# Five gates and the output projection of a hybrid layer from native float32 products to three products of hi and lo, with GpSimd taking the differences

## The chip, the cores and the metric

The kernel runs on one core of a Trainium2 chip. The metric is the time of one execution on the device in microseconds (us), and the figure compared is the median of several runs.

## The reference

Two blocks work on 256 rows of width 1024 in float32. The first, in which the change lies, is a hybrid layer:

```python
h = rms_norm(x, g_mix)
u_ssm, q, k, v, qi, ki, wi, qm, gates = split(h @ w_in)      # gates: 3 x 1024 columns
y_ssm = s5_branch(u_ssm, ...)            # scan over 256 steps, gelu, y * sigmoid(y @ w_glu)
y_dsa = dsa_branch(q, k, v, qi, ki, wi, pos)   # index scores, top 64 keys, 8 heads of 64
y_mem = memory_branch(qm, km, vm)              # 4 heads of 128 over 256 memory rows
g_s, g_d, g_m = split(sigmoid(gates), 3)
merged = g_s * (y_ssm @ w_up_ssm) + g_d * (y_dsa @ w_up_dsa) + g_m * (y_mem @ w_up_mem)
x = x + merged @ w_out
x = x + hier_moe(rms_norm(x, g_ffn), ...)      # 32 experts, top 2 of a group
```

The second block, run for two layers, has two gated feed-forward parts, windowed attention, gated linear attention and projections of its own. The change leaves it alone.

## The kernel before

**Work and tiles.** The 256 rows are two tiles of 128 (t = 0, 1). A weight is streamed in units of 128 x 2048 elements (1 MB): four blocks of 128 rows by 512 columns. A panel of 512 columns over 1024 rows has two units (halves 0 and 1). SyncE (SP) issues the weight loads in one fixed order; every engine has its own program, and semaphores join them. The order on each engine is that of the program: an instruction that waits holds all behind it.

**Two ways to multiply.** In the first block a unit is multiplied as it lies in float32 (`raw_rows`, line 1018 inside it): a "native" product, one matmul instruction for each block of 128 rows and each t. The trace shows such a matmul as two records. In the second block a weight is split into `hi`, the value rounded to a shorter format by a ScalarE copy (line 1592), and `lo`, the difference raw - hi taken by VectorE (line 2065) or GpSimd (line 3041). A product is then three matmuls: hi x hi, hi x lo, lo x hi (`split_products`, lines 967 to 969, called by `rows_unit` and `rows_panel`).

**Buffers.** In the first block six raw units can be in the box at once (`pre_raw`: the three of `raw` and the three of `w_lo`); `pre_load` lets a unit in when the one six places earlier has been used (`unit_used`). The three `w_hi` buffers hold the gates' results (`gates1`) in this time. `W` is a large area that is reused stage by stage; the scan's sine and cosine tables lie where later the attention's `probs` and the experts' raw units are.

**The order around the change.** TensorE: the scan over 16 tiles with the pieces of the projections `km`, `vm`, `kvi`, `q`, `qm` between; gate 0; the glu product; gates 1 and 2; transposes `dqT` and `dkT` (line 1109; they wait for the events `dq` and `dk` of `heads`); the index scores `isc` (line 1095); gate 3; for t = 0 the scores S, gate 4, then, after the event `probs`, the transposes PT (line 1109) and the products O (line 1228); for t = 1 the same with gate 5; the memory attention with the two `up` products of the first branch; the other four `up` products; the transposes of the merged rows; the output projection `wo`; the routing and the experts.

VectorE: the scan (lines 2240 to 2253); line 2259; after the glu sigmoids line 2269; squares and sums for the head norms (2280, 2282); after ScalarE's roots the scaling (2287, 2290) and the rope (2298 to 2304) for q, k and the index heads; the copies to `kdup` (2331, 2333), which end the event `dk`; the scaling of `qm` and `km`; then for each t the index sum (2364 to 2369), eight rounds of MAX8 and MATCH_REPLACE8 (2373, 2375), and the mask (2377, 2379); the softmax (2393 to 2412); the merging of gates and `up` products (2436 to 2441).

ScalarE: evacuations with a scale (`copy_out`, line 1599); the sigmoids of the glu (1705), the roots (1606, 1608 and 1709, 1711) between the glu and the evacuation of gates 1 and 2; the transposed heads; relu (1728); gate 3; exponentials (1741); gates 4 and 5; the three sigmoids over `gates1` (1767); the copies of the transposed merged rows to `a_full` (1774).

GpSimd: its share of the scan (3049 to 3057), then nothing until four table loads after the first block's residual, then differences in the second block (3041).

```python
def gate(c):
    raw_rows(halves(("gate", c)), [("gate", c, t) for t in range(2)])
```

Of the kernel before, what the change touches and what calls it, by code (L numbers as in the profile page):

```python
# [48 lines left out]
PRE_RAW = 6  # L49
UNIT = 2048  # L50
# [10 lines left out]
           "rope_trig u_rows scanned rotated mixed gelu_in gelu evacuated heads heads_turned values "  # L61
# [59 lines left out]
def plan():  # L121
# [64 lines left out]
    mark("scanned", *range(SSM_TILES)); mark("rotated", *range(SSM_TILES)); mark("mixed", *range(SSM_TILES))  # L186
    mark("gelu_in", 0, 1); mark("gelu", 0, 1)
# [59 lines left out]
    turn("m", (0, 1, 2, 3), rows=True, gained=False, stats=False, split=False)  # L247
# [197 lines left out]
def bass_hybrid_moe_then_swa_gla(nc, A, out):  # L445
# [4 lines left out]
    with ExitStack() as ctx:  # L450
# [22 lines left out]
        gates1 = view_at("gates1", [P, NT, 6, 512], at_hi, F32)  # L473
# [3 lines left out]
        s_out = view_at("s_out", [P, 2, 2, SEQ], at_al, F32)  # L477
# [90 lines left out]
        qT = area(o + 6144, 4, SEQ)  # L568
        kT = area(o + 7168, 4, SEQ)
# [24 lines left out]
        moe_hi = [y_flat[1][:, 1024:1024 + UNIT]] + [w_hi[:, (PRE_UNITS + i) % SPLIT, :] for i in (2, 0, 1)]  # L594
# [77 lines left out]
        unit_used = semaphore("unit_used")  # L672
        pre_loaded = [semaphore(f"pre_loaded{i}") for i in range(PRE_RAW)]
# [22 lines left out]
        class Engine:  # L696
# [27 lines left out]
            def pre_view(self, name):  # L724

                nk, w = unit_shape[name]
                return pre_raw[self.pre_slot(name)][0][:, 0:nk * w].rearrange("p (k n) -> p k n", n=w)

# [126 lines left out]
        def _(sp):  # L855
# [30 lines left out]
            def load_expert(name, half, e, ahead=None):  # L886

                n0 = tiles.at[(name, half)][0]
                if ahead is None:
                    if n0 < 2:  # L890
                        sp.wait_ge(done["branch"], marks["branch"].number("ssm", {}) + 1)
                    else:
                        sp.wait_ge(unit_used, PRE_UNITS + 1 - PRE_RAW + n0 - 2)
                else:
                    sp.wait_ge(expert_used, E.expert_number((name, half)) + (ahead - (MOE_RAW - 1)))
                m = A[{"g": "w_gate", "u": "w_up", "d": "w_down"}[name[0]]][0]
                nk = UNIT // m.shape[2]
                rows = slice(half * nk * P, (half + 1) * nk * P)
                src = m[e, rows, :].rearrange("(p k) n -> p (k n)", k=nk)
                sp.dma_start(E.expert_raw((name, half))[0], src).then_inc(  # L900
                    expert_loaded[n0 % MOE_RAW], 16)
# [45 lines left out]
        def _(pe):  # L947
# [28 lines left out]
            def rows_unit(name, fills, dst, lhs, k0, first, final, fresh=None):  # L976

                hi, lo = unit(name)
                nk, w = unit_shape[name]
                for t in range(2):  # L980
                    if fresh:

                        pe.wait_ge(done["turned"], nth("turned", (fresh, k0 // 4, t)))
                    for k in range(nk):
                        m = split_products(dst[t][:, 0:w], lhs[0][:, k0 + k, t * P:t * P + P],
                                           lhs[1][:, k0 + k, t * P:t * P + P], hi[:, k, :], lo[:, k, :],
                                           first and k == 0, final and k == nk - 1 and t == 0, skip_group_check=True)
                    if final and t == 0:
                        fill(m, fills[0])
                m.then_inc(unit_used, 1)  # L990
                if final:
                    close(fills[1], dst[1])
# [199 lines left out]
            def gate(c):  # L1192
                raw_rows(halves(("gate", c)), [("gate", c, t) for t in range(2)])

            gate(0)
# [55 lines left out]
            for c in range(2):  # L1251
                raw_rows(halves(("wo", c)), [("wo", c, t) for t in range(2)], fresh="m")
# [318 lines left out]
        def _(act):  # L1571
# [21 lines left out]

            def copy_out(name, signal_event, dst, src=None, func=ACT.Copy, scale=1.0, signal="evacuated"):
                act.wait_ge(bank_filled[bank_of[name]], fills(name))
                p_ = psum(name)
                if src is not None:
                    p_ = src(p_)
                act.activation(dst, p_, func, scale=scale).then_inc(bank_freed[bank_of[name]], 1)
                act.wait_ge(bank_freed[bank_of[name]], fills(name))  # L1600
                if signal_event is not None:
                    act.sem_inc(done[signal], 1)
# [69 lines left out]
            for i, (n, dst, w) in enumerate((("km", km_sb, 512), ("vm", vm_sb, 512), ("kvi", kvi, 452), ("q", q_sb, 512),  # L1672
                                             ("qm", qm_sb, 512))):
                if i < 3:
                    tables(1 + i)
                for t in range(2):
                    copy_out((n, t), (n, t), dst[:, t, 0:w], lambda p_: p_[:, 0:w],
                             scale=r_of["mem" if n in ("km", "vm") else "x"][:, t:t + 1])
            act.wait_ge(done["rope_angle"], nth("rope_angle", 0))
# [12 lines left out]
            def gate(c):  # L1692
                for t in range(2):
                    copy_out(("gate", c, t), None, gates1[:, t, c, :], scale=r_of["x"][:, t:t + 1])

            for h in range(2):
# [5 lines left out]
            for h in range(2):  # L1702
# [4 lines left out]
                act.sem_inc(done["evacuated"], 1)  # L1707
            act.wait_ge(done["meansq"], nth("meansq", "heads1"))
# [48 lines left out]
            def with_gate(t, when):  # L1757
                if when == 1:
                    gate(4 + t)
# [10 lines left out]
            for hh in range(2):  # L1770
                for t in range(2):
                    name = ("mT", hh, t)
                    act.wait_ge(bank_filled[bank_of[name]], fills(name))
                    act.activation(a_full[:, 4 * hh:4 * hh + 4, t * P:t * P + P],
                                   psum(name).rearrange("p (k s) -> p k s", s=P), ACT.Copy).then_inc(bank_freed[bank_of[name]], 1)
                    act.wait_ge(bank_freed[bank_of[name]], fills(name))
                    act.sem_inc(done["turned"], 1)

            def expert_rounded(name, half, ahead=0, back=6):
# [3 lines left out]
                if n0 == 2:  # L1783
                    act.wait_ge(unit_used, E.unit_value(("vm", 1)) + 1)
                elif n0 < 4:
                    act.wait_ge(done["rows"], nth("rows", ("m", 1, 1)))
                else:
                    act.wait_ge(expert_used, E.expert_number(u) + (ahead + 1 - back))
# [269 lines left out]
        def _(dve):  # L2058
# [172 lines left out]
            for T in range(SSM_TILES):  # L2231
# [22 lines left out]
                dve.wait_ge(done["scanned"], nth("scanned", T))  # L2254
            for h in range(2):
# [172 lines left out]
            for i, br in enumerate(("ssm", "dsa", "mem")):  # L2428
                for c in range(2):
                    dve.wait_ge(done["gates"], nth("gates", br))  # L2430
                    for t in range(2):
# [6 lines left out]
                        else:  # L2438
# [6 lines left out]
                            else:  # L2445
                                ins.then_inc(vector_step, 1)
                                dve.wait_ge(vector_step, step.next())
            dve.wait_ge(tables_loaded, 16)
# [567 lines left out]
        def _(pool):  # L3016
# [42 lines left out]

            pool.wait_ge(done["residual"], nth("residual", ("wo", 1, 1)))  # L3060
# [100 lines left out]
```

## Time and profile before

| | |
|---|---|
| median of 3 runs | 2525.36 us (2524.77 to 2529.39) |
| the profiled execution, its own time | 2529.46 us |
| its span | 2527.5 us |
| mean granted clock of TensorE | 0.958 of full speed |
| TensorE busy | 92% of the span |
| VectorE busy | 59% |
| ScalarE busy | 46% |
| GpSimd busy | 17% |
| instructions | 29085 |

The profile is of one execution. The span runs from its first instruction to its last, and times in it count from its start. The engines are PE (TensorE matmul), PEld (TensorE weight load), DVE (VectorE), ACT (ScalarE), POOL (GpSimd) and SP (SyncE). An operation's time in it contains what it stands still for after its start. L12 is line 12 of the kernel.

### The profile page before, as it was taken

To read this page: it belongs to the slowest core of one execution; us is meant where nothing else is said; L and a number is where in the kernel's file an instruction comes from. 1 tells how busy PE (TensorE), PEld (TensorE's weight loads), DVE (VectorE), ACT (ScalarE), POOL (GpSimd) and SP (SyncE) were. 2 spreads that over 40 slices of the span, in tenths; PEclk is the share of its full clock that TensorE was granted. 3 is DMA by queue.
4 is the path that set the end of the run, shared out by engine and by line. 5 is a ranking of instruction groups with operands and counts; after the bars stand their busy time and mean duration, and the time that the engine had idled before them with its cause. 6 is when DMAs were issued, how large, how long until landed. Compare 5 with 4: busy or idle time off the path is not lost.

```text
span 2527.5 us, 29085 instructions
## 1 busy us (share of the span) xinstructions
PE 2315.9 (92%) x9901; PEld 1652.8 (65%) x9901; DVE 1484.9 (59%) x1501; ACT 1155.2 (46%) x1173; POOL 424.7 (17%) x151
## 2 busy tenths in 40 slices
PE   6899895999999999989988889999899988889997
PEld 4344544665665665658877766788688776667886
DVE  6948337888888888855545434455455464424554
ACT  4112414667667667643324546433343244464432
POOL 2640000000000000010005455400100053555000
PEclk8899997999999999999989899999999998999999
DMA  5233242899999999945543233555355332434652
GB/s 211 67 117 127 73 168 110 333 364 367 364 362 366 363 362 367 374 167 191 179 146 102 84 127 130 174 184 185 118 184 196 128 128 82 133 117 138 201 184 93
DMA packets 166450, 496.80 MB, mean 197 GB/s; under 512 B 10272, under 2 KB 21792, under 8 KB 136400
## 3 DMA queue, kind: packets, MB, share of 16 engines
q1 hardware_dynamic: 164528, 491.70, 54.9%
q10 hardware_dynamic: 1616, 3.24, 0.4%
q8 instruction: 57, 0.93, 0.1%
q0 software_dynamic: 208, 0.59, 0.1%
q14 instruction: 41, 0.34, 0.0%
HBM read 494.45 MB, written 1.05 MB: 196 GB/s over the span
## 4 chain that ended last, share of the span: by engine, by line
PE 63%; issue 14%; DVE 12%; POOL 6%; ACT 3%; DVEq 0%; DMA 0%; ACTq 0%; POOLq 0%
PE ps L967 11%; PE ps L968 11%; PE ps L969 11%; PE ps L1347 9%; POOL w_lo L3041 6%; PE ps L1328 5%; PE ps L1332 5%; PE ps L1018 4%; PE ps L1038 1%; PE ps L1316 1%; PE ps L1109 1%; PE ps L1385 1%; DVE W_r L2704 1%; ACT w_hi L1790 1%; PE ps L1364 1%
## 5 line engine op out<-in xcount | busy, mean ns | idle before, releaser
L3041 POOL TENSOR_TENSOR w_lo<-raw,w_hi 128x2048 fp32r<-128x2048 f32 x72 | 334.9, 4669 | 1599.7 <-ACT w_hi L1592 1404.5
L1592 ACT ACTIVATE w_hi<-raw 128x2048 fp32r<-128x2048 f32 (+1 forms) x204 | 379.0, 1866 | 459.2 <-PE ps L969 417.9
L967 PE MATMUL ps<-w_hi,a_hi 128*128 128x512 f32 (+1 forms) x1216 | 476.6, 392 | 54.6 <-POOL w_lo L3041 29.8
L968 PE MATMUL ps<-w_lo,a_hi 128*128 128x512 f32 (+1 forms) x1216 | 467.1, 384 | 0.0
L969 PE MATMUL ps<-w_hi,a_lo 128*128 128x512 f32 (+1 forms) x1216 | 465.1, 383 | 0.0
L2065 DVE TENSOR_TENSOR w_lo<-raw,w_hi 128x2048 fp32r<-128x2048 f32 (+1 forms) x132 | 293.1, 2227 | 264.8 <-ACT w_hi L1592 257.5
L967 PEld LDWEIGHTS ps<-w_hi,a_hi 128*128 128x128 f32 x1216 | 235.8, 194 | 105.7 <-POOL w_lo L3041 32.5
L969 PEld LDWEIGHTS ps<-w_hi,a_lo 128*128 128x128 f32 x1216 | 235.4, 194 | 44.5
L968 PEld LDWEIGHTS ps<-w_lo,a_hi 128*128 128x128 f32 x1216 | 236.3, 194 | 40.9
L1328 PE MATMUL ps<-w_hi,W_r 128*128 128x512 f32 x468 | 190.8, 408 | 5.4 <-DVE w_lo L2704 4.7
L967 PE MATMUL ps<-w_hi,y_hi 128*128 128x512 f32 x384 | 156.6, 408 | 18.4 <-DVEq L2530 18.4
L968 PE MATMUL ps<-w_lo,y_hi 128*128 128x512 f32 x384 | 153.7, 400 | 0.0
L969 PE MATMUL ps<-w_hi,y_lo 128*128 128x512 f32 x384 | 152.7, 398 | 0.0
L1328 PEld LDWEIGHTS ps<-w_hi,W_r 128*128 128x128 f32 x468 | 89.2, 191 | 55.2 <-issue 30.9
L2704 DVE TENSOR_TENSOR w_lo<-lo_f,w_hi 128x2048 fp32r<-128x2048 f32 x48 | 109.1, 2289 | 19.6 <-ACT w_hi L1790 15.7
L1820 ACT ACTIVATE xn<-ps 64x512 f32<-64x512 f32 x78 | 46.4, 595 | 141.1 <-PE ps L1332 140.3
L2704 DVE TENSOR_TENSOR raw_r<-raw,w_hi 128x2048 fp32r<-128x2048 f32 x40 | 90.9, 2290 | 22.8 <-ACT w_hi L1790 20.7
L1347 PE MATMUL ps<-lo_f,W 128*64 128x512 f32 x232 | 103.2, 594 | 0.0
L967 PEld LDWEIGHTS ps<-w_hi,y_hi 128*128 128x128 f32 x384 | 74.2, 193 | 36.0 <-issue 20.3
L1347 PE MATMUL ps<-raw,W 128*64 128x512 f32 x216 | 96.5, 596 | 0.0
L1332 PE MATMUL ps<-raw_r,W_r 128*128 128x512 f32 x240 | 94.9, 396 | 0.0
L1332 PE MATMUL ps<-w_lo,W_r 128*128 128x512 f32 x232 | 92.7, 399 | 0.0
(403 smaller groups left out, 3692.4 us busy)
## 6 DMA issues: line engine op xcount, KB each, us to landing
raw<-in_w_in SPq DMA_DIRECT2D x56, 1024.0 KB, 5.1
raw<-in_ffn_w_gate SPq DMA_DIRECT2D x44, 1024.0 KB, 5.1
raw<-in_ffn_w_up SPq DMA_DIRECT2D x44, 1024.0 KB, 5.1
raw<-in_ffn_w_down SPq DMA_DIRECT2D x40, 1024.0 KB, 5.0
raw<-in_w_up SPq DMA_DIRECT2D x30, 1024.0 KB, 7.9
raw<-in_w_gate SPq DMA_DIRECT2D x30, 1024.0 KB, 7.0
lo_f<-in_w_up SPq DMA_DIRECT2D x30, 1024.0 KB, 8.1
lo_f<-in_w_down SPq DMA_DIRECT2D x29, 1024.0 KB, 7.6
```

Source lines behind the costliest of these rows:

```text
L967: pe.matmul(dst, a_h, b_h, start=first, stop=False, **kw)
L968: pe.matmul(dst, a_h, b_l, start=False, stop=False, **kw)
L969: return pe.matmul(dst, a_l, b_h, start=False, stop=final, **kw)
L1018: m = pe.matmul(dst[t][:, 0:w], lhs[:, k0 + k, t * P:t * P + P], b[:, k, :], start=i == k == 0, stop=i == last and k == nk - 1 and t == 0, ...
L1328: m = pe.matmul(dst, a, hi[:, k * 512:k * 512 + 512], start=half == 0 and k == 0, stop=False, skip_group_check=True)
L1332: m = pe.matmul(dst, a, lo[:, k * 512:k * 512 + 512], start=False, stop=half == 1 and k == 3, skip_group_check=True)
L1347: m = pe.matmul(dst[c], hidT[:, 2 * half + r, :], w[:, r * D + c * 512:r * D + c * 512 + 512], start=half == 0 and r == 0, stop=half == 1 ...
L1592: act.activation(E.view(w_hi, name), E.view(raw, name), ACT.Copy).then_inc(hi_split, 1)
L1820: act.activation(dst[0:SLOTS], ps[SLOTS:P, b, :], ACT.Copy).then_inc(done["lower"], 1)
L2065: tt(E.view(w_lo, name), E.view(raw, name), E.view(w_hi, name).bitcast(F32), ALU.subtract)\
L2704: tt(E.expert_raw(u)[1], E.expert_raw(u)[0], E.expert_hi(u).bitcast(F32), ALU.subtract).then_inc(expert_lo, 1)
L3041: pool.tensor_tensor(E.view(w_lo, name), E.view(raw, name), E.view(w_hi, name).bitcast(F32), ALU.subtract)\
```

## The change

The gates 1 to 5 and the two panels of the output projection (14 units, the list `PRE_SPLIT`) are multiplied in three products of hi and lo; gate 0, the glu, the `up` products and all before stay native. The normed input gets a hi (`g_hi`, ScalarE, after `vm`) and a lo (`g_lo`, VectorE, after the scan), and the merged rows are split part by part by ScalarE and VectorE. Each of the 14 units gets its hi by a ScalarE copy and its lo by a GpSimd difference, written over the raw unit. There are three hi buffers, so a copy waits until the unit three places earlier has been used. The gates' results move out of `w_hi` into `W`, where they lie until the merged rows are done; so the loads of the first two expert units wait for these rows.

```diff
+PRE_SPLIT = [(n, kh) for n in [("gate", c) for c in range(1, 6)] + [("wo", c) for c in range(2)] for kh in range(2)]
...
-    turn("m", (0, 1, 2, 3), rows=True, gained=False, stats=False, split=False)
+    turn("m", (0, 1, 2, 3), rows=True, gained=False, stats=False)
...
-        gates1 = view_at("gates1", [P, NT, 6, 512], at_hi, F32)
...
-        s_out = view_at("s_out", [P, 2, 2, SEQ], at_al, F32)
+        s_out = view_at("s_out", [P, 2, 2, SEQ], at_yl + 4 * 2 * 4 * SEQ, F32)
+        g_hi, g_lo = y_lo[:, 0:2].rearrange("p a k s -> p (a k) s"), a_lo
...
-        qT = area(o + 6144, 4, SEQ)
-        kT = area(o + 7168, 4, SEQ)
+        gates1 = area(o, NT, 6, 512); o += 6144
+        qT = area(o, 4, SEQ); o += 1024
+        kT = area(o, 4, SEQ); o += 1024
...
+            def pre_halves(self, name):
+
+                nk, w = unit_shape[name]
+                hi, lo = w_hi[:, PRE_SPLIT.index(name) % SPLIT], pre_raw[self.pre_slot(name)][1]
+                return [v[:, 0:nk * w].rearrange("p (k n) -> p k n", n=w) for v in (hi, lo)]
...
                 if ahead is None:
                     if n0 < 2:
-                        sp.wait_ge(done["branch"], marks["branch"].number("ssm", {}) + 1)
+                        sp.wait_ge(done["rows"], marks["rows"].number(("m", 1, 1), {}) + 1)
...
             def rows_unit(name, fills, dst, lhs, k0, first, final, fresh=None):
 
-                hi, lo = unit(name)
+                if name in PRE_SPLIT:
+                    pe.wait_ge(pre_lo, PRE_SPLIT.index(name) + 1)
+                    hi, lo = E.pre_halves(name)
+                else:
+                    hi, lo = unit(name)
...
             def gate(c):
-                raw_rows(halves(("gate", c)), [("gate", c, t) for t in range(2)])
-
-            gate(0)
+                pe.wait_ge(done["gate_rows"], nth("gate_rows", "lo"))
+                rows_panel(halves(("gate", c)), [("gate", c, t) for t in range(2)], (g_hi, g_lo))
+
+            raw_rows(halves(("gate", 0)), [("gate", 0, t) for t in range(2)])
...
             for c in range(2):
-                raw_rows(halves(("wo", c)), [("wo", c, t) for t in range(2)], fresh="m")
+                rows_panel(halves(("wo", c)), [("wo", c, t) for t in range(2)], fresh="m")
...
+            def pre_hi_(name):
+
+                n0 = PRE_SPLIT.index(name)
+                if n0 >= SPLIT:
+                    act.wait_ge(unit_used, E.unit_value(PRE_SPLIT[n0 - SPLIT]) + 1)
+                act.wait_ge(pre_loaded[E.pre_slot(name)], units.at[name][0] // PRE_RAW * 16 + 16)
+                act.activation(E.pre_halves(name)[0], E.pre_view(name), ACT.Copy).then_inc(pre_hi, 1)
+
+            def pre_ahead(name, extra=1):
+                split_ahead(E, PRE_SPLIT, pre_hi_, name, extra)
...
+                if n == "vm":
+                    act.wait_ge(unit_used, E.unit_value(("vm", 1)) + 1)
+                    act.wait_ge(done["turned"], nth("turned", ("x", 1, 1)))
+                    act.activation(g_hi, a_full[:, :, :], ACT.Copy).then_inc(done["gate_rows"], 1)
+                    act.wait_ge(done["gate_rows"], nth("gate_rows", "hi"))
...
             def gate(c):
+                if c > 0:
+                    pre_ahead((("gate", c), 1), int(c < 5))
                 for t in range(2):
                     copy_out(("gate", c, t), None, gates1[:, t, c, :], scale=r_of["x"][:, t:t + 1])
 
+            pre_ahead((("gate", 1), 0), 1)
...
+            pre_ahead((("gate", 2), 0), 0)
             act.wait_ge(done["meansq"], nth("meansq", "heads1"))
...
             def with_gate(t, when):
-                if when == 1:
+                if when == 0:
+                    pre_ahead((("gate", 4 + t), 1), 1 - t)
+                else:
                     gate(4 + t)
...
+            pre_ahead((("wo", 1), 0), 0)
+            turned_hi("m")
+            pre_ahead((("wo", 1), 1), 0)
...
+            dve.wait_ge(done["gate_rows"], nth("gate_rows", "hi"))
+            tt(g_lo[:, :, :], a_full[:, :, :], g_hi.bitcast(F32), ALU.subtract).then_inc(done["gate_rows"], 1)
+            dve.wait_ge(done["gate_rows"], nth("gate_rows", "lo"))
...
+            turned("m")
             dve.wait_ge(tables_loaded, 16)
...
+            for i, name in enumerate(PRE_SPLIT):
+                pool.wait_ge(pre_hi, i + 1)
+                hi, lo_ = E.pre_halves(name)
+                pool.tensor_tensor(lo_, E.pre_view(name), hi.bitcast(F32), ALU.subtract).then_inc(pre_lo, 1)
+
             pool.wait_ge(done["residual"], nth("residual", ("wo", 1, 1)))
```

`split_ahead` emits the copies of the list up to the named unit and so many beyond it. The list counted from 1: gate 1 has splits 1 and 2, gate 2 has 3 and 4, gate 3 has 5 and 6, gate 4 has 7 and 8, gate 5 has 9 and 10, the output projection 11 to 14. In `turned("m")` VectorE takes, for each of four parts, the difference of the transposed rows in PSUM and their hi.

## Rows read from the trace of the kernel before

**Rows 1.** The page's part 1: busy time and share of each engine.

```profile
PE 2315.9 (92%) x9901; PEld 1652.8 (65%) x9901; DVE 1484.9 (59%) x1501; ACT 1155.2 (46%) x1173; POOL 424.7 (17%) x151
```

**Rows 2.** Busy time by stretch: us, each engine's busy us, clock, DMA.

```profile
190.00:250.00 60.00, 57.94 (x165) 28.02 (x166) 48.94 (x103) 17.56 (x25) 0.00 (x0) 1.00 0.38 123
250.00:300.00 50.00, 41.31 (x189) 27.69 (x188) 17.79 (x20) 19.53 (x48) 0.00 (x0) 0.93 0.25 84
```

**Rows 3.** TensorE in order of time: start, us, line, count, [idle before and releaser].

```profile
189.93 14.00 PE L1018 MATMUL ps<-lo_f,a_full 128*128 128x512 f32 x32
...
219.41 1.53 PE L1109 MATMUL ps<-C,W 128*128 128x128 f32 x12 [0.78 <-DVE W L2333]
...
262.50 3.67 PE L1109 MATMUL ps<-C,W 128*128 128x128 f32 x16 [6.18 <-DVE W L2412]
...
273.79 14.00 PE L1018 MATMUL ps<-raw,a_full 128*128 128x512 f32 x32
...
287.82 1.97 PE L1109 MATMUL ps<-C,W 128*128 128x128 f32 x16
...
353.12 7.03 PE L1018 MATMUL ps<-raw,a_full 128*128 128x512 f32 x16
...
381.06 1.97 PE L1109 MATMUL ps<-C,x_sb 128*128 128x128 f32 x16
```

**Rows 4.** VectorE in order of time, 160 to 360 us.

```profile
167.18 2.14 DVE L2259 SCALAR_TENSOR_TENSOR W<-W,C,ps 128x256 f32<-128x256 f32 x4 [13.49 <-PE ps L973]
192.73 1.23 DVE L2269 TENSOR_TENSOR y_full<-y_full,W 128x1024 f32<-128x1024 f32 x1 [23.41 <-ACTq L1707]
...
196.51 0.29 DVE L2280 TENSOR_TENSOR xn<-W 128x128 f32<-128x128 f32 x1
...
211.03 0.69 DVE L2300 TENSOR_TENSOR W<-W 128x512 f32<-128x512 f32 x1
...
212.49 1.23 DVE L2304 TENSOR_TENSOR W<-xn,W 128x1024 f32<-128x1024 f32 x1
...
219.13 0.23 DVE L2333 COPY W<-W 128x128 f32<-128x128 f32 x1
...
248.50 0.42 DVE L2377 SCALAR_TENSOR_TENSOR W<-W 128x256 f32<-128x256 f32 x1
...
260.15 2.29 DVE L2412 TENSOR_TENSOR W<-W,C 128x2048 f32<-128x2048 f32 x1
...
283.77 2.29 DVE L2412 TENSOR_TENSOR W<-W,C 128x2048 f32<-128x2048 f32 x1
...
351.88 0.69 DVE L2441 TENSOR_TENSOR xn<-xn,W 128x512 f32<-128x512 f32 x1
```

**Rows 5.** ScalarE in order of time: evacuation of gate 1, and the relus.

```profile
207.25 1.41 ACT L1599 ACTIVATE gates<-ps,C 128x512 f32<-128x512 f32 x2
...
223.71 2.74 ACT L1728 ACTIVATE W<-ps 128x512 f32<-128x512 f32 x4 [1.58 <-PE ps L1095]
```

**Rows 6.** TensorE in a later layer: first and last of 24 records of a unit.

```profile
1243.66 0.50 PE L967 MATMUL ps<-w_hi,a_hi 128*128 128x512 f32 x1
...
1249.05 0.39 PE L969 MATMUL ps<-w_hi,a_lo 128*128 128x512 f32 x1
```

**Rows 7.** The page's part 5: busy us, mean ns of one, idle before.

```profile
L1592 ACT ACTIVATE w_hi<-raw 128x2048 fp32r<-128x2048 f32 (+1 forms) x204 | 379.0, 1866 | 459.2 <-PE ps L969 417.9
```

**Rows 8.** GpSimd and VectorE in later layers, all engines in order of time.

```profile
1337.31 10.03 POOL L3041 TENSOR_TENSOR w_lo<-raw,w_hi 128x2048 fp32r<-128x2048 f32 x2 [222.35 <-ACT w_hi L1592]
...
1338.75 4.15 DVE L2280 TENSOR_TENSOR W<-W 128x1024 f32<-128x1024 f32 x1 [8.70 <-ACTq L1602]
...
1342.93 1.22 DVE L2282 TENSOR_REDUCE C<-W 128x16 f32<-128x1024 f32 x1
...
1521.89 4.51 POOL L3041 TENSOR_TENSOR w_lo<-raw,w_hi 128x2048 fp32r<-128x2048 f32 x1 [4.29 <-ACT w_hi L1592]
```

**Rows 9.** VectorE beside several queued GpSimd differences.

```profile
1357.07 5.35 DVE L2287 TENSOR_TENSOR W<-W,C 128x1024 f32<-128x1024 f32 x1 [5.54 <-ACT C L1608]
```

More of the change, by code:

```diff
@@ L60 @@
 SIGNALS = ("meansq rstd rows gained turned_hi turned ssm_act ssm_vec ssm_params ssm_weights trig angle rope_angle "
-           "rope_trig u_rows scanned rotated mixed gelu_in gelu evacuated heads heads_turned values "
+           "rope_trig u_rows scanned rotated mixed gate_rows gelu_in gelu evacuated heads heads_turned values "
            "relued maxed exped probs probs_turned branch gates residual route_in route silu hidden "
@@ L186, in plan @@
     mark("scanned", *range(SSM_TILES)); mark("rotated", *range(SSM_TILES)); mark("mixed", *range(SSM_TILES))
+    mark("gate_rows", "hi", "lo")
     mark("gelu_in", 0, 1); mark("gelu", 0, 1)
@@ L593, in bass_hybrid_moe_then_swa_gla @@
         y_flat = [b[:, :, :, :].rearrange("p a k s -> p (a k s)") for b in (y_hi, y_lo)]
-        moe_hi = [y_flat[1][:, 1024:1024 + UNIT]] + [w_hi[:, (PRE_UNITS + i) % SPLIT, :] for i in (2, 0, 1)]
+        moe_hi = [y_flat[1][:, 1024:1024 + UNIT]] + [w_hi[:, (len(PRE_SPLIT) + i) % SPLIT, :] for i in (2, 0, 1)]
         out_parts = y_flat[0][:, 0:D].rearrange("p (c n) -> p c n", c=2)
@@ L672, in bass_hybrid_moe_then_swa_gla @@
         unit_used = semaphore("unit_used")
+        pre_hi = semaphore("pre_hi")
+        pre_lo = semaphore("pre_lo")
         pre_loaded = [semaphore(f"pre_loaded{i}") for i in range(PRE_RAW)]
@@ L1769, in _ @@
             act.dma_start(iota, A["head_rows"][0:SEQ].partition_broadcast(P)).then_inc(tables_loaded, 16)
[L1770 to L1777, printed above, removed]
+            pre_ahead((("wo", 1), 0), 0)
+            turned_hi("m")
+            pre_ahead((("wo", 1), 1), 0)
             def expert_rounded(name, half, ahead=0, back=6):
@@ L1783, in expert_rounded @@
                 if n0 == 2:
-                    act.wait_ge(unit_used, E.unit_value(("vm", 1)) + 1)
+                    act.wait_ge(unit_used, E.unit_value((("gate", 5), 1)) + 1)
                 elif n0 < 4:
-                    act.wait_ge(done["rows"], nth("rows", ("m", 1, 1)))
+                    act.wait_ge(unit_used, PRE_UNITS - 2 + {0: 0, 1: 1, 3: 2}[n0])
                 else:
```

## The prediction

> **What bounds the kernel now.** I read the page's busy shares first: TensorE is busy 92% of the span, so a change that saves TensorE time looks like a sure gain [rows 1]. That is a mean over the span. The change sits between 165 and 381 us, so the second view was the busy time by stretch. From 190 to 250 us TensorE is full and VectorE has 49 of 60 us; from 250 to 300 us TensorE is busy for only 41 of 50 [rows 2]. The third view was TensorE's order of time: after gate 2 it waits at 219.41 for a VectorE copy (line 2333, the head pairs `kdup`), and at 262.50 it waits 6.18 us for line 2412 (the probabilities of t=0) [rows 3]. So two chains of VectorE end last in this stage, both set off by line 2269 at 192.73. One goes through the squares, ScalarE's roots and the rope to `dk` at 219.36; the other goes on through the two top-k searches to `probs` at 262.44 [rows 4, 5]. TensorE's gates 1 to 4 are filler beside them. Only gate 5 (from 273.79) and the output projection (353.12 to 381.06) are TensorE's own path [rows 3].
>
> **What TensorE saves.** A native panel is 32 records in 14.0 us (16 matmuls in two records each) [rows 3]. One unit in three products is 24 records and takes 5.6 us from 1243.66 to 1249.28 [rows 6], so a panel takes 11.1 us and saves 3.0 with its close. Seven panels are 21 us of TensorE work, about 0.8% of the span if all of it were on the path.
> - Gates 1 and 2: 6 us, worth nothing, as `dk` ends later than they do. Gates 3 and 4: 6 us, hidden below the top-k; TensorE already idles 6.18 us behind them.
> - Gate 5: it starts with the scores of t=1 done at 273.79, and the probabilities it must wait for are ready at 286.06 (line 2412, 283.77 plus 2.29), 12.3 us on. The next transposes start at 287.82 [rows 3, 4]. So 1.8 of its 3 us count.
> - Output projection: 27.9 us become four units of 5.6, 22.4: 5.5 us. Against it stands the split of the merged rows: `turned("m")` puts a ScalarE copy and a VectorE difference in front of each part where one ScalarE copy stood. The first difference can run when VectorE ends its last sum at 352.6 [rows 4], and takes about 0.7, so the products start near 353.3 and not 353.12: 0.2 us. Net 5.3.
>
> Gain on the path: 1.8 + 5.3 = 7.1 us.
>
> **What is added.** Fourteen copies of 128x2048 on ScalarE, 1.87 us each (26 us) [rows 7], and fourteen differences on GpSimd. One alone took 4.51 us, from 1521.89 [rows 8]. The copy `g_hi` follows `vm` near 101 us, where ScalarE is mostly idle. The difference `g_lo` (2.3 us) runs in VectorE's gap of 13.5 us that ends at 167.18 [rows 4]. The first two splits run while the rows of gate 0 do and push the gelu back by 1.3 us to about 172; its reader on TensorE ends as gate 1 starts, at 189.93 [rows 3], and takes 7 us, so it has some 10 us of slack. All three are free; if that cover were gone they would cost 1.9, 2.3 and 1.3 us.
>
> Each GpSimd difference reads SBUF beside VectorE's chain. What that costs stands in the later layers. A VectorE product of 128x1024 that takes 1.23 us alone took 4.15 when it started at 1338.75: the GpSimd operation from 1337.31 is over 4.5 us on, at 1341.8, and the product ended 1.1 us after that, at 1342.90. A reduction of 128x1024, with one input, took its normal 1.22 right beside the next GpSimd operation [rows 8]. With several differences queued, the same product took 5.35 us [rows 9]. So a VectorE operation with two SBUF inputs stands still until the running GpSimd operation ends, gets one turn, and the next GpSimd operation follows. The Trainium skill says this as a rule (SBUF — State Buffer, Who interferes with whom): a VectorE instruction with two SBUF inputs contends with a GpSimd one that reads SBUF, and the loser is blocked for the whole instruction. The trace agrees with 4.15 us against 1.23; by that rule the top-k's searches, with one input, stay untouched.
>
> The steps of the `dk` chain:
> - Split 3 of the list (gate 2, first half) is emitted after the glu sigmoids, whose end releases line 2269 at 192.73: ScalarE copies from 192.7 to 194.6. GpSimd waits out the product then running and holds the ports from 195.2 to 199.7. The small product due at 196.51 [rows 4] ends near 199.9: +3.1 us. The roots and line 2287 move from 207.26 to 210.35.
> - ScalarE evacuates gate 1 only after the roots (207.25 + 3.1), 1.41 us [rows 5], and then emits splits 4 and 5: copies ready at 213.65 and 215.5. GpSimd gets the ports when line 2298 ends (214.1) and holds them to 218.6. Line 2300 ends at 219.2, GpSimd holds to 223.7, line 2302 ends at 224.3 and line 2304 at 225.6, against 213.72 before [rows 4]: +8.8 more, +11.9 together. `dk` comes at 231.2.
> - TensorE reaches the second half of gate 2 near 206.6, and its low half is there at 218.6: a new wait of 12 us. It ends near 226 at the low clock, still before `dk`: hidden by VectorE's delay, and about 3 us if that delay is gone.
>
> The steps of the top-k chain, moved by 11.9:
> - Splits 6 and 7 follow ScalarE's last relu (226.45 before, about 239.5 now, with TensorE at the low clock). GpSimd runs from 241.4 to 250.4. Line 2377, due at 248.50 + 11.9, waits to 250.8: +1.9 at most, as only its two-input form is hit; I take 1.8. TensorE's gate 3 waits 1.7 us for its second half, hidden.
> - Splits 8 and 9 follow gate 3's evacuation; GpSimd from 254.0 to 263.0. The second line 2377, due at 262.2, waits 0.8.
> - Split 10 meets only reads of PSUM. The last four run while the up projections end. They can hold line 2441, but VectorE idles about 2 us of each 3.6 there, and by my count it has caught up before the merged rows are due: 0. Without that slack it would be up to 10 us.
>
> Price on the path: 11.9 + 1.8 + 0.8 = 14.5 us at `probs` of t=0.
>
> **What is moved and costs nothing.** The first two expert loads wait for the merged rows (about 352) and not for the first branch, and the expert loads queued behind them on SP go with them. The output projection's loads are ahead of them. Their first reader is ScalarE at 398, some 45 us later, and eight loads of 1 MB at 2.8 to 5 us each fit; without that cover it would be about 5 us. GpSimd's four table loads come after the residual as before. The places of `gates1` and `s_out` change no duration.
>
> **Sum.** +14.5 - 7.1 = +7.4 us. The profiled execution has a span of 2527.5 and a time of 2529.5, which is 4.1 above the median of 2525.4. The difference carries over: 2536.9 on its scale, 2532.8 on the median's. I forecast 2533.
>
> **Unknown prices.** Nothing shows MAX8 or MATCH_REPLACE8 beside a GpSimd difference. Nearest is the reduction, untouched [rows 8]: 0. At the other end, if they stood still like the product [rows 8, 9], splits 6 to 9 could cost up to 12 us in all. I take 0. Line 2369 of t=1 is due at 253.9 and GpSimd starts at 254.0: if the order turns, it costs 4.5 us; I leave it out of the sum and in the range.
>
> **Rivals.**
> - *The ports cost little* (VectorE gets its turn, or my times for the splits are off): `dk` stays near 219.4, but gate 2 still waits for the chain roots, evacuation, copy, difference, which ends at 207.25 + 1.41 + 1.87 + 4.5 = 215.0. Then 5.6 us at partly low clock: TensorE reaches the transposes near 222 and the top-k starts 2.6 us late. +2.6 - 7.1 = -4.5: 2521. It is decided by whether a VectorE product beside a difference keeps 1.2 us; [rows 8, 9] speak against it.
> - *Faster*: TensorE is the bound after all, as the 92% suggests, and the 21 us come out: 2505. It needs `dk` and `probs` not to be last. Against: both waits in [rows 3].
> - *More collisions*: line 2369, a second one in the first top-k, or the searches themselves: +4.5 to +12, 2537 to 2545. For: GpSimd is busy for about 20 of the 35 us there.
> - *Half*: one of splits 4 and 5 misses the rope: 2528.
>
> **How the numbers follow.** The forecast has 0.40 (its own range 2530 to 2537), more collisions 0.20, ports cost little 0.24 (2517 to 2525), half 0.13, faster 0.03. 0.2%, about what a measurement of this kernel can tell from no change, is 5.05 us: 2520.3 and 2530.4 are the limits. Faster: 0.03 and 0.10 of the fourth, 0.13. Same: the rest of it, half, and the lower tail of the forecast, 0.29. Slower: 0.58. The range runs from the fourth case to most of the collisions: 2520 to 2543.
>
> **What would show it.** Right: GpSimd with 14 more differences of 4.5 to 5.7 us; line 2280 (128x128), 2300 and 2302 at 3 to 5 us instead of 0.3 to 0.7; TensorE waiting about 12 us for a GpSimd difference inside gate 2; `dk` near 231; line 2412 near 275; the output projection in 22.4 us. Wrong: rope operations at their old durations, a wait for `dk` at 219, or the projection behind a split that isn't ready.

## The result, and the profile after

The changed kernel takes 2537.45 us (median of 6 runs, 2533.44 to 2539.02), the kernel before 2525.51 beside it (6 runs, 2521.66 to 2529.39). The ratio is 1.0043, 95% interval 1.0032 to 1.0054: slower by 8.1 to 13.6 us. The forecast was 2533.0 with a range of 2520 to 2543. The profiled execution took 2536.8 us with a span of 2534.7, against a span of 2527.5 before: 7.2 us.

The page of the changed kernel, its part on busy time (busy us, share of the span, instructions):

```profile
PE 2293.9 (90%) x10013; PEld 1669.6 (66%) x10013; DVE 1514.0 (60%) x1506; ACT 1183.8 (47%) x1188; POOL 489.4 (19%) x165
```

TensorE gave up work as meant [rows 1], and the kernel is slower. The mean over the span can't show why; the two stretches of the stage can. Busy time by stretch of the changed kernel, columns as in [rows 2]:

```profile
190.00:250.00 60.00, 42.14 (x176) 32.83 (x174) 51.03 (x71) 25.04 (x29) 23.69 (x5) 0.86 0.32 104
250.00:300.00 50.00, 36.28 (x180) 30.46 (x179) 27.97 (x49) 21.07 (x44) 13.72 (x3) 0.86 0.26 85
```

From 190 to 250 us TensorE falls from 57.9 us to 42.1. VectorE rises from 48.9 to 51.0 and yet runs only 71 instructions where it ran 103. GpSimd goes from nothing to 23.7 us. The granted clock falls from 1.00 to 0.86.

VectorE of the changed kernel in order of time. Its lines stand 36 further down: 2269, 2280, 2300, 2302, 2304, 2333, 2377, 2412, 2420 and 2441 of before are 2305, 2316, 2336, 2338, 2340, 2369, 2413, 2448, 2456 and 2477 here.

```profile
191.50 1.22 DVE L2305 TENSOR_TENSOR y_full<-y_full,W 128x1024 f32<-128x1024 f32 x1 [21.73 <-ACTq L1742]
...
195.27 3.33 DVE L2316 TENSOR_TENSOR xn<-W 128x128 f32<-128x128 f32 x1
...
212.84 4.88 DVE L2336 TENSOR_TENSOR W<-W 128x512 f32<-128x512 f32 x1
...
217.75 4.92 DVE L2338 TENSOR_TENSOR W<-W 128x512 f32<-128x512 f32 x1
...
229.34 0.23 DVE L2369 COPY W<-W 128x128 f32<-128x128 f32 x1
...
239.59 0.41 DVE L2411 MATCH_REPLACE8 W<-W 128x256 f32<-128x256 f32 x1
...
240.04 0.43 DVE L2409 MAX8 W<-W 128x8 f32<-128x256 f32 x1
...
246.94 2.04 DVE L2413 SCALAR_TENSOR_TENSOR W<-W 128x256 f32<-128x256 f32 x1
...
260.34 1.96 DVE L2413 SCALAR_TENSOR_TENSOR W<-W 128x256 f32<-128x256 f32 x1
...
273.47 2.29 DVE L2448 TENSOR_TENSOR W<-W,C 128x2048 f32<-128x2048 f32 x1
...
342.71 4.00 DVE L2477 TENSOR_TENSOR xn<-xn,W 128x512 f32<-128x512 f32 x1
```

GpSimd of the changed kernel in order of time (L3100 is the difference; the bracket is its idle time before and what ended it; x2 is two differences in one row):

```profile
193.54 4.91 POOL L3100 TENSOR_TENSOR raw_r<-raw,w_hi 128x2048 fp32r<-128x2048 f32 x1 [16.20 <-ACT w_hi L1616]
212.49 9.63 POOL L3100 TENSOR_TENSOR raw_r<-raw,w_hi 128x2048 fp32r<-128x2048 f32 x2 [14.04 <-ACT w_hi L1616]
239.54 9.15 POOL L3100 TENSOR_TENSOR w_lo<-lo_f,w_hi 128x2048 fp32r<-128x2048 f32 x2 [17.42 <-ACT w_hi L1616]
252.81 4.63 POOL L3100 TENSOR_TENSOR w_lo<-lo_f,w_hi 128x2048 fp32r<-128x2048 f32 x1 [4.11 <-ACT w_hi L1616]
257.40 4.62 POOL L3100 TENSOR_TENSOR raw_r<-raw,w_hi 128x2048 fp32r<-128x2048 f32 x1
```

Read the two together. The difference that starts at 193.54 ends at 198.45, and the 128x128 product next to it ends at 198.60 after 3.33 us, against 0.29 in [rows 4]. Those from 212.49 end near 217.3 and 222.1; lines 2336 and 2338 end at 217.72 and 222.67, after 4.88 and 4.92 us instead of 0.69. The masks of line 2413 end within 0.3 us of the differences at 248.69 and 262.02. Between them, at 239.59 and 240.04, the searches (MATCH_REPLACE8, MAX8) keep 0.41 and 0.43 us beside the same differences.

TensorE of the changed kernel in order of time (L1124 is line 1109 of before, L1110 is 1095, L1244 is 1228):

```profile
217.22 0.79 PE L978 MATMUL ps<-w_hi,y_lo 128*128 128x512 f32 x1 [11.56 <-POOL raw_r L3100]
...
229.62 2.77 PE L1124 MATMUL ps<-C,W 128*128 128x128 f32 x12 [3.33 <-DVE W L2369]
233.13 3.14 PE L1110 MATMUL ps<-W 64*128 64x256 f32 x16 [0.73 <-ACTq L1629]
...
275.81 3.68 PE L1124 MATMUL ps<-C,W 128*128 128x128 f32 x16 [11.72 <-DVE W L2448]
279.28 4.52 PE L1244 MATMUL ps<-W 128*128 128x128 f32 x32
...
299.96 1.97 PE L1124 MATMUL ps<-C,W 128*128 128x128 f32 x16 [1.06 <-DVE W L2448]
...
365.80 0.47 PE L978 MATMUL ps<-w_hi,a_hi 128*128 128x512 f32 x1 [0.22 <-DVEq L2138]
...
388.21 1.97 PE L1124 MATMUL ps<-C,x_sb 128*128 128x128 f32 x16
```

The work that TensorE saved has turned into waits: 11.56 us in the middle of gate 2 for a difference, 3.33 for the copies of the head pairs, 11.72 for the probabilities (6.18 in [rows 3]). ScalarE's new copies are not what delays VectorE: line 2323 (2287 before), which waits for ScalarE's roots, starts 17.6 us behind line 2305 where it started 14.5 behind line 2269, and these 3.0 us are the hold of line 2316 alone. The output projection takes 22.4 us (365.80 to 388.21) where it took 27.9.

**Where the time went.** The start of line 2269 is a common mark: 192.73 before, 191.50 after. The 1.2 us between them aren't the change's. Gate 0's 32 records, which are native in both, took 15.70 us at a granted clock of 0.97 from 126 to 190 us in the profile of before, and 14.00 at 1.00 in that of after. A second profiled execution of the changed kernel (e5 below) has the 15.70 again, and its mark at 192.88; e4, which is the kernel before up to this place, has the 14.00 and its mark at 191.46. So nothing shows the change to move the mark. Counted from the mark:

| point | before | after | e5 | differences |
|---|---|---|---|---|
| line 2333 / 2369 done (`dk`) | 26.6 | 38.1 | 38.1 | +11.4, +11.5 |
| probabilities of t=0 done | 69.7 | 84.3 | 86.3 | +14.6, +16.6 |
| transposes of t=1 start | 95.1 | 108.5 | 110.2 | +13.4, +15.1 |
| output projection done | 188.3 | 196.7 | 198.4 | +8.4, +10.0 |

So the change costs 8.4 us in one trace and 10.0 in the other. The first is 7.2 us by spans because of gate 0: behind the output projection the two spans are equal (2146.4 and 2146.5 us). That is not so in every execution; in the other profiles this stretch takes from 2142.7 to 2146.3 us (2143.0 in e5).

### The profile page after: what moved, and what is told of

It is laid out like the page before. It is cut to its first block, busy times and chain, and to the rows that moved or that the text cites. A ratio compares the mean times of both kernels' runs of the same rounds, so it can differ in the third digit from the quotient of the medians.

```text
span 2534.7 us, 29360 instructions
## 1 busy us (share of the span) xinstructions
PE 2293.9 (90%) x10013; PEld 1669.6 (66%) x10013; DVE 1514.0 (60%) x1506; ACT 1183.8 (47%) x1188; POOL 489.4 (19%) x165
## 4 chain that ended last, share of the span: by engine, by line
PE 62%; issue 14%; DVE 14%; POOL 6%; ACT 4%; DVEq 0%; DMA 0%; ACTq 0%; POOLq 0%
PE ps L978 11%; PE ps L979 11%; PE ps L980 11%; PE ps L1363 9%; POOL w_lo L3078 6%; PE ps L1344 5%; PE ps L1348 5%; PE ps L1033 2%; PE ps L1053 1%; PE ps L1332 1%; PE ps L1124 1%; PE ps L1401 1%; DVE W_r L2741 1%; DVE a_lo L2117 1%; ACT w_hi L1823 1%
## 5 line engine op out<-in xcount | busy, mean ns | idle before, releaser
L978 PE MATMUL ps<-w_hi,a_hi 128*128 128x512 f32 (+1 forms) x1248 | 487.5, 391 | 63.2 <-POOL w_lo L3078 31.6
L980 PE MATMUL ps<-w_hi,a_lo 128*128 128x512 f32 (+1 forms) x1328 | 508.6, 383 | 0.0
L979 PE MATMUL ps<-w_lo,a_hi 128*128 128x512 f32 (+1 forms) x1240 | 475.0, 383 | 0.0
L978 PEld LDWEIGHTS ps<-w_hi,a_hi 128*128 128x128 f32 x1248 | 241.0, 193 | 115.5 <-POOL w_lo L3078 33.8
L980 PEld LDWEIGHTS ps<-w_hi,a_lo 128*128 128x128 f32 x1328 | 256.2, 193 | 48.9
L2741 DVE TENSOR_TENSOR w_lo<-lo_f,w_hi 128x2048 fp32r<-128x2048 f32 x48 | 109.1, 2289 | 19.0 <-ACT w_hi L1823 15.1
L1626 ACT ACTIVATE W<-ps,C 128x512 f32<-128x512 f32 (+2 forms) x62 | 41.6, 671 | 156.0 <-PE ps L980 59.7
L2741 DVE TENSOR_TENSOR raw_r<-raw,w_hi 128x2048 fp32r<-128x2048 f32 x40 | 90.9, 2291 | 24.4 <-ACT w_hi L1823 22.4
```

What stands on the lines that cost most here:

```text
L978: pe.matmul(dst, a_h, b_h, start=first, stop=False, **kw)
L979: pe.matmul(dst, a_h, b_l, start=False, stop=False, **kw)
L980: return pe.matmul(dst, a_l, b_h, start=False, stop=final, **kw)
L2741: tt(E.expert_raw(u)[1], E.expert_raw(u)[0], E.expert_hi(u).bitcast(F32), ALU.subtract).then_inc(expert_lo, 1)
```

## The experiments

### e1: only gate 5 and the output projection

The two parts that the prediction called TensorE's own path go to three products, gates 1 to 4 stay native.

```diff
-PRE_SPLIT = [(n, kh) for n in [("gate", c) for c in range(1, 6)] + ...
+PRE_SPLIT = [(n, kh) for n in [("gate", c) for c in [5]] + ...
...
 def gate(c):
+    if (("gate", c), 0) not in PRE_SPLIT:
+        return raw_rows(halves(("gate", c)), fills)
```

> Only gate 5 and the output projection (6 units) go in three products; gates 1 to 4 stay native. Mine: these three panels lie on TensorE's own path, and no GpSimd difference meets the rope or the top-k, so the time falls below the kernel before by 1.8 for gate 5 and 5.3 for the projection: -7 us, ratio to before 0.997. Rival (GpSimd differences cost wherever they run, or the clock takes the gain back): within 2 us of before. Rival (every panel saves 3 us on the path): -9 us, and adding gates 1 to 4 would have given more still.

Measured: 2519.16 us (5 runs, 2518.49 to 2520.34) against 2528.01 of the kernel before; ratio 0.9965, 0.9952 to 0.9979. TensorE in order of time:

```profile
262.32 3.67 PE L1124 MATMUL ps<-C,W 128*128 128x128 f32 x16 [6.19 <-DVE W L2452]
...
374.03 1.97 PE L1124 MATMUL ps<-C,x_sb 128*128 128x128 f32 x16
```

The wait at the probabilities is that of before, 6.19 us, and the projection ends 181.5 us behind the mark (192.56), 6.9 earlier than before: 1.7 between the transposes of t=0 and those of t=1 (gate 5), 5.1 behind them (the projection). The gain term of 7.1 us holds. The medians alone couldn't tell it from the rival of 9 us, as they are 8.9 apart; the trace does. That gates 1 to 4 would have given nothing is not shown here, but by the waits of the changed kernel and by e2.

### e2: only gates 1 and 2

The other side: gates 1 and 2 in three products, all else native, the merged rows unsplit.

```diff
-PRE_SPLIT = [... for c in range(1, 6)] + [("wo", c) for c in range(2)] ...
+PRE_SPLIT = [... for c in [1, 2]] ...
...
-    rows_panel(halves(("wo", c)), ..., fresh="m")
+    raw_rows(halves(("wo", c)), ..., fresh="m")
```

> Only gates 1 and 2 (4 units) go in three products, all else native. Mine: the whole delay of dk stays, about +11 us at line 2412's probabilities, and nothing is earned, so +10 to +12 us over before (ratio 1.004 to 1.005), as much as the whole change or more. Rival (the loss comes from the top-k's collisions or from the output projection's split): within 3 us of before. Rival (TensorE's wait of 12 us in gate 2 is the cause and not the ports): the trace would show VectorE's rope at its old durations.

Measured: 2533.97 us (10 runs, 2531.17 to 2535.71) against 2528.01; ratio 1.0024, 1.0014 to 1.0033. Slower, as expected, but by 6 us and not by 10 to 12. VectorE, and below it TensorE, in order of time:

```profile
195.12 3.33 DVE L2327 TENSOR_TENSOR xn<-W 128x128 f32<-128x128 f32 x1
...
212.69 4.87 DVE L2347 TENSOR_TENSOR W<-W 128x512 f32<-128x512 f32 x1
217.59 0.69 DVE L2349 TENSOR_TENSOR W<-W 128x512 f32<-128x512 f32 x1
```

```profile
268.32 1.97 PE L1124 MATMUL ps<-C,W 128*128 128x128 f32 x16 [0.20 <-DVE W L2459]
270.12 3.74 PE L1247 MATMUL ps<-W 128*128 128x128 f32 x32
```

My expectation missed that this list ends with split 4: split 5 is the first of gate 3, so only one rope operation is held (4.87) and the next is free (0.69). Two holds are 3.0 + 4.2 = 7.2 us, which is where `dk` and the probabilities stand. Of these, 1.9 come back at once: gates 3 and 4 are native here and fill TensorE, so it has idled only 0.20 us, and the transposes and the product with the values take 1.97 and 3.74 us, where after 6.2 us of idling they take 3.67 and 4.0.

### e3, e7 and e4: GpSimd alone, without any split

The kernel before, with operations on GpSimd whose result nobody uses, behind the evacuation of gate 1: two differences (e3), four (e7), or six that only write (e4). Nothing of the reference's computation changes, and TensorE waits for none of them. (ScalarE and VectorE wait for their end at the merged rows, more than 100 us later.)

```diff
+pool.wait_ge(bank_freed[bank_of[("gate", 1, 1)]], E.fills(("gate", 1, 1)))
+for i in range(2):                     # e7: 4; e4: 6, pool.memset(spare_out, 0.0)
+    pool.tensor_tensor(spare_out, a_full[:, :, :], a_full[:, :, :], ALU.subtract).then_inc(spare, 1)
+    pool.wait_ge(spare, i + 1)
```

> The kernel before, with two GpSimd differences of 128x2048 more that nobody reads in time, started when gate 1 is evacuated (about 209 us); nothing of the computation is changed. Mine (the ports): two rope operations stand still for 4 to 5 us each, dk comes about 9 us late, and the time rises by 8 to 9 us, though TensorE, ScalarE and the weights are untouched. Rival (TensorE's wait for gate 2's low half): no change, within 1 us.

> The kernel before with four unused GpSimd differences at the same place, twice those of the earlier run, which made dk 6.5 us late and cost 3 to 4 us in all because TensorE's transposes then ran at the higher clock. Mine: four rope operations are held, dk comes 15 us late, 2 us come back by the clock once only, so +12 to +13 us over before. Rival (a fixed cost of having GpSimd at work there): +3 to +6.

> As the run with two differences, but GpSimd writes only: six fills of 128x2048 with zero into a buffer that nobody reads. Mine: operations that read nothing from SBUF don't stop VectorE's two-input operations, so the time is that of before within 2 us, however long GpSimd is busy. Rival (GpSimd's being busy is enough): each fill holds one rope operation, so +5 to +10 us.

Measured, against 2528.01 for e3 and e4 and 2527.85 for e7:

| kernel | us (runs) | ratio, 95% interval |
|---|---|---|
| e3, two differences | 2531.18 (11) | 1.0016, 1.0007 to 1.0025 |
| e7, four differences | 2539.49 (5) | 1.0051, 1.0037 to 1.0064 |
| e4, six that only write | 2527.39 (11) | 0.9997, 0.9988 to 1.0006 |

VectorE, and below it TensorE, of the kernel with four differences (its mark is at 192.09):

```profile
213.67 3.97 DVE L2303 TENSOR_TENSOR W<-W 128x512 f32<-128x512 f32 x1
217.68 3.97 DVE L2305 TENSOR_TENSOR W<-W 128x512 f32<-128x512 f32 x1
221.68 4.50 DVE L2307 TENSOR_TENSOR W<-xn,W 128x1024 f32<-128x1024 f32 x1
```

```profile
274.97 1.97 PE L1111 MATMUL ps<-C,W 128*128 128x128 f32 x16 [1.12 <-DVE W L2415]
...
391.68 1.97 PE L1111 MATMUL ps<-C,x_sb 128*128 128x128 f32 x16
```

Four differences of 4.2 us on GpSimd hold four products of VectorE (line 2301, 4.50 us for 1.23, and the three shown), +3.3 us each. `dk` and the probabilities come 13.1 us later, and 11.3 are left behind the output projection; the median is 11.6 us above the kernel before, a little under the 12 to 13 expected. No low half is late here and ScalarE makes no copies of weights, so the whole loss is that of VectorE's held operations. This is the decisive run for the main term: unused differences alone delay the probabilities by 13.1 us, where the change delays them by 14.6.

The kernel that only writes, GpSimd and then VectorE:

```profile
207.51 11.12 POOL L3066 MEMSET m_full<- 128x2048 f32 x6 [41.17 <-ACT gates L1601]
```

```profile
208.50 1.22 DVE L2301 TENSOR_TENSOR xn<-W 128x1024 f32<-128x1024 f32 x1
209.75 0.69 DVE L2303 TENSOR_TENSOR W<-W 128x512 f32<-128x512 f32 x1
...
217.06 1.64 DVE L2334 COPY W<-W 128x128 f32<-128x128 f32 x1
```

GpSimd is busy for 11 us and the products keep 1.22 and 0.69 us. So it is not GpSimd's activity, nor its writing, that holds a product with two inputs; of what a difference does, its reading is left. One copy was held, 1.64 us instead of 0.23, once.

The kernel with two differences, 3.2 us slower by medians, came out under my 8 to 9 us. The two holds are there, 6.5 us at the probabilities, but the expectation left out what TensorE does then:

```profile
268.73 1.97 PE L1111 MATMUL ps<-C,W 128*128 128x128 f32 x16 [1.15 <-DVE W L2415]
```

It waits 1.15 us instead of 6.18 and does the transposes in 1.97 us and not 3.67. As in e2 some 2 us come back, and 4.7 are left behind the projection; the measured interval is 1.8 to 6.3.

### e5: the changed kernel again

> The changed kernel itself, beside the others of this set. By the profile, from the end of the glu to the end of the output projection, it is 8.4 us behind the kernel before; the medians of the first comparison said 11.9 with an interval from 8.1 to 13.6. I expect +8 to +10 us, ratio 1.0032 to 1.004.

Measured: 2536.67 us (5 runs, 2532.84 to 2538.88) against 2527.85; ratio 1.0036, 1.0023 to 1.005. That is 5.8 to 12.6 us, 8.8 by medians. The 8.4 and 10.0 us of the two traces lie inside both intervals. The kernel before alone stood at 2525.51, 2528.01 and 2527.85 us in the three sets, so the 11.9 between the first two medians is not something for which a cause has to be found.

VectorE, GpSimd and TensorE of this execution (its mark is at 192.88):

```profile
248.32 4.08 DVE L2413 SCALAR_TENSOR_TENSOR W<-W 128x256 f32<-128x256 f32 x1
```

```profile
242.93 9.18 POOL L3100 TENSOR_TENSOR w_lo<-lo_f,w_hi 128x2048 fp32r<-128x2048 f32 x2 [19.41 <-ACT w_hi L1616]
```

```profile
234.57 5.55 PE L1110 MATMUL ps<-W 64*128 64x256 f32 x16 [0.73 <-ACTq L1629]
```

The terms are close to those of the first trace, but for one. The index scores took 5.55 us here (granted clock 0.50 from 234.5 to 240.2) and 3.14 there. ScalarE's last relu, behind which splits 6 and 7 follow, ends 2.0 us later against the mark, GpSimd starts 2.0 us later, and the first mask is held for 4.08 us and not 2.04. So what this collision costs is not fixed: here it went with TensorE's clock ahead of it.

### e6: split 5 behind the relus

The changed kernel, but ScalarE emits split 5 after its relus, so that it should miss the rope.

```diff
-pre_ahead((("gate", c), 1), int(c < 5))
+pre_ahead((("gate", c), 1), int(c < 5 and c != 2))
```

> The changed kernel with split 5 (gate 3, first half) emitted after the relus and not right after split 4, so that one GpSimd difference fewer meets the rope. Mine: one of the two held rope operations goes back to 0.7 us, dk comes 4.2 us earlier, the new wait of TensorE at gate 3 is hidden under the top-k, and the time falls 3 to 4 us below the changed kernel. Rival (TensorE's waits for halves are what costs): it gets slower, as gate 3 then waits some 6 us more.

Measured: 2539.79 us (5 runs, 2535.16 to 2540.77); ratio to the kernel before 1.0045, 1.0032 to 1.0059. It was to be 3 to 4 us below the changed kernel and is not; by medians it is 3.1 above, a difference that the two intervals don't show. GpSimd, and below it VectorE and TensorE:

```profile
237.77 4.53 POOL L3100 TENSOR_TENSOR raw_r<-raw,w_hi 128x2048 fp32r<-128x2048 f32 x1 [20.26 <-ACT w_hi L1616]
242.27 9.28 POOL L3100 TENSOR_TENSOR w_lo<-lo_f,w_hi 128x2048 fp32r<-128x2048 f32 x2
```

```profile
243.04 4.05 DVE L2413 SCALAR_TENSOR_TENSOR W<-W 128x256 f32<-128x256 f32 x1
247.12 4.58 DVE L2415 TENSOR_SCALAR W<-W 128x256 f32<-128x256 f32 x1
...
263.89 4.59 DVE L2415 TENSOR_SCALAR W<-W 128x256 f32<-128x256 f32 x1
```

```profile
242.45 0.77 PE L978 MATMUL ps<-w_hi,y_lo 128*128 128x512 f32 x1 [7.48 <-POOL raw_r L3100]
```

The first half of the expectation came true: `dk` is done 33.8 us behind the mark (191.85), 4.2 earlier than in the changed kernel. But three differences now run in a row from 237.8 to 251.5, across the end of the top-k. They hold the mask (4.05) and the operation behind it, and a later split holds that again for t=1. The probabilities are done 89.8 us behind the mark, 5.5 and 3.5 later than in the two traces of the changed kernel. The rival for this run, that TensorE's waits for halves cost the time, forecast it slower too, and its wait is there: TensorE stands 7.48 us at gate 3. But that wait is hidden, as TensorE still idles 11.43 us ahead of the probabilities (11.72 in the changed kernel); what moves them is VectorE's held operations. The collision was moved, not removed, and it found an operation that I had taken to be safe: TENSOR_SCALAR, with one input, takes 4.58 us instead of 0.29. The Trainium skill names it (SBUF — State Buffer, Who interferes with whom): copies and tensor_scalar can enter a mode that takes both port pairs, if their operands allow it, and can then contend with GpSimd. This trace agrees, with 4.58 us beside a difference.

### e8: gates 0 and 5 and the output projection

The late parts of e1, and gate 0, whose two differences VectorE does itself in the gap ahead of the gate (its rows wait for them).

```diff
-PRE_SPLIT = [... [("gate", c) for c in range(1, 6)] + ...
+PRE_SPLIT = [... [("gate", c) for c in [0, 5]] + ...
...
 dve.wait_ge(done["gate_rows"], nth("gate_rows", "lo"))
+for i, name in enumerate(PRE_SPLIT[0:2]):
+    dve.wait_ge(pre_hi, i + 1)
+    hi, lo_ = E.pre_halves(name)
+    tt(lo_, E.pre_view(name), hi.bitcast(F32), ALU.subtract).then_inc(front_lo, 1)
```

> Gate 0, gate 5 and the output projection in three products, gates 1 to 4 native; VectorE takes gate 0's two differences in its idle 13 us ahead of the gelu, GpSimd the other six. Gate 0 lies between the scan and the glu, so TensorE's 2.9 us there should come off the path on top of the late three: 9 to 11 us below before, ratio about 0.996, 3 us below the late three. Rival (the glu waits for the gelu, or the differences come late): no better than the late three, -7 to -9.

Measured: 2516.97 us (5 runs, 2516.0 to 2520.62) against 2527.85; ratio 0.9963, 0.995 to 0.9977. VectorE in order of time:

```profile
156.56 5.03 DVE L2302 TENSOR_TENSOR raw_r<-raw,w_hi 128x2048 fp32r<-128x2048 f32 x2
...
188.97 1.23 DVE L2317 TENSOR_TENSOR y_full<-y_full,W 128x1024 f32<-128x1024 f32 x1 [19.02 <-ACTq L1750]
```

The differences take 5.03 us of VectorE's gap, and the mark comes at 188.97; with a native gate 0 at the same clock of 1.00 it comes at 191.5 (2.5 us, near the 3.0 that a panel saves). The kernel is faster than the kernel before and than the changed one. Its lead over e1 is 2.1 us by spans (2514.6 and 2516.7), but the intervals of the two ratios overlap almost wholly, so that lead isn't shown.

## Why the prediction was right, and which terms were off

The time fell inside the range, some 4.5 us above the forecast of 2533, and the mechanism is the one forecast: TensorE's saving is worth little where VectorE's chains end last, and GpSimd's differences make those chains longer. The sum was +7.4 us; the traces have +8.4 and +10.0, and the runs intervals of 8.1 to 13.6, above the sum, and 5.8 to 12.6. The single terms, in the two traces of the changed kernel (after and e5):

| step of the prediction | forecast | after | e5 |
|---|---|---|---|
| split 3 meets line 2280 | +3.1 | +3.0 (3.33 for 0.29) | +3.0 |
| splits 4, 5 meet lines 2300, 2302 | +8.8 | +8.4 (4.88, 4.92 for 0.69) | +8.5 |
| new wait of TensorE in gate 2 | 12, hidden | 11.56, hidden | 11.51, hidden |
| gates 1 to 4 save | 0 on the path | 0 | 0 |
| first line 2377 | +1.8 | +1.6 | +3.7 (4.08 for 0.43) |
| second line 2377 | +0.8 | +1.5 | +1.5 |
| searches, line 2369 of t=1 | 0 | 0 | 0 |
| line 2441 held, caught up | 0 | 0 (4.00 to 4.18 for 0.69, three times) | 0 |
| gate 5 | -1.8 | -1.7 | -1.7 |
| output projection | -5.3 | -5.0 | -5.1 |
| product with the values of t=0 | not in the sum | +0.5 | +0.2 |

That gates 1 to 4 save nothing is read from the sum of the holds: in both traces it makes up the whole delay at the probabilities (14.5 of 14.6, 16.7 of 16.6).

**A slip in the prediction.** It has the first line 2377 due "at 248.50 + 11.9". 248.50 is the start of the second one, that of t=1. The first is this row of the kernel before:

```profile
236.71 0.43 DVE L2377 SCALAR_TENSOR_TENSOR W<-W 128x256 f32<-128x256 f32 x1
```

236.71 + 11.9 is 248.6, and 250.4 less 248.6 is the 1.8 that stands in the sum, so the sum is not touched.

**Mis-sized.** The first mask most of all: "+1.9 at most" was wrong as a bound, as e5 has 3.7. GpSimd was put down to start 48.7 us behind the mark; it started 48.0 behind it in one trace and 50.1 in the other. The second mask: I had it due 69.5 us behind the mark and GpSimd done at 70.3; it was due at 68.8 and GpSimd done at 70.5, so it waited 1.5 us and not 0.8. The projection: it takes 5.5 us less, but the stretch ahead of it is 0.4 to 0.5 longer and not 0.2; 0.2 of that is the first product's wait for VectorE. Against these stand 0.4 to 0.5 us too much on the `dk` chain. And the product with the values behind the transposes took 4.52 and 4.24 us, against 4.02 in the kernel before. That is not shown to come from the longer wait ahead of it: it took 4.34 us in e4 after 5.44 us of idling and 3.77 in e6 after 11.43. Together +1.0 and +2.6.

**Luck.** Line 2369 of t=1 kept its 0.42 us because the next difference started 0.4 us behind its end in the first trace, and 0.4 in e5; the prediction gave it no term and put it in the range. And "only its two-input form is hit" held in the changed kernel because no difference was queued when the mask's one-input operation came; e6 shows what happens when one is.

**The clock has two sides.** In the kernel before, 16 transposes take 3.67 us after 6.18 us of idling, at a granted clock of 0.50; in e2, e3 and e7, after 0.2 to 1.2 us, and in e8 after 2.9, they take 1.97 at 1.00: the levels of 1.2 and 2.4 GHz. So the old wait already cost 1.7 us in the transposes, which no wait shows, and a kernel that keeps TensorE busy until the probabilities come gets them back. This is why e2 and e3 lose less than their holds. The change doesn't get them back, as its gates finish earlier: 3.68 us after 11.72 of idling.

**The rivals.** *The ports cost little* falls with e7: four unused differences, no late half, +11.3 us behind the projection. *Faster* falls with the measured time, and the trace says why: what TensorE saves in gates 1 to 4 became waits, 11.56 us in gate 2 alone. *Half* falls: both splits 4 and 5 met the rope (4.88 and 4.92). *More collisions* named times that the first median touches, but not what happened: line 2369 of t=1 kept its time, and so did the searches at 239.59 and 240.04. Such collisions do exist one step aside, as e6 shows. No run here took the differences of gates 1 to 4 away from GpSimd, so whether these gates can be split without a loss stays open.

## What to carry to other kernels

Before making a panel cheaper, ask which engine's chain ends last behind it: the same edit gained 6.9 us at the two places where TensorE's own work was the path (gate 5 and the projection), and nothing at the four gates where it was filler. A GpSimd operation that reads SBUF is not free helper work: count what VectorE runs beside it, and price each operation with two SBUF inputs there, and after e6 each tensor_scalar, at the rest of the GpSimd instruction. When such a collision is moved, follow it to its new place first, or give the difference to VectorE in a stretch where it idles, as e8 does.

## What the runs showed of the hardware

- VectorE beside a GpSimd difference: a product with two SBUF inputs is held (0.69 to 3.97 or 4.9 us), and a TENSOR_SCALAR with one (0.29 to 4.58); MAX8 and MATCH_REPLACE8 are not (0.43 and 0.41). The Trainium skill puts the searches' case as a rule (SBUF — State Buffer, Who interferes with whom): with at most one SBUF input and outside the two-port modes there is no contention; the trace agrees with the 0.43 and 0.41 us.
- Six GpSimd writes in a row (11.12 us) held no product, but one copy of 128x128 took 1.64 us instead of 0.23. By the same section of the Trainium skill a VectorE instruction with two SBUF inputs contends with GpSimd's reads and not with its writes, and e4 agrees with 1.22 and 0.69 us.
- Gate 0, the same 32 native records, took 15.70 us (before, e1, e5) or 14.00 (after, e2, e3, e4, e6, e7), with the changed kernel in both. What decides it stays open. It is why places are compared here from a mark and not from the span's start: with a native gate 0 the mark itself lies anywhere from 191.3 to 192.9.
- The changed kernel's collisions are not the same in each execution: the first mask was held to 2.04 us in one trace and 4.08 in the other, behind index scores of 3.14 and 5.55 us.
